# Routing moved into the mixing stage, with slot tables scattered to DRAM instead of one-hot products

## What was changed

The routing of a token tile is done inside the mixing stage, two and three tiles behind it, on VectorE (`route_a`, `route_b`) with the ranks on TensorE (`rank`). Each (token index, weight) pair is scattered by GpSimd, six small indirect DMAs per token tile, into `slot_rows` in DRAM, where each expert has a region of fixed size. In the expert loop the one-hots, the slot matmuls and VectorE's index arithmetic are gone: GpSimd reads a 128 x 2 table per tile from `slot_rows`, once ahead of the gather (`load_g`) and once ahead of the scatter-add (`load_s`), since each has its own pair of buffers. GpSimd's elementwise work for the shared expert moves to VectorE, and weights of expert 2 are loaded as soon as the shared expert's matmuls have read their buffers. The blank table is written to DRAM at the start.

```diff
 GpSimd, mixing stage:
+            def scatter_slots(t, k0, k1):
+                r = slice(0, ROWS[t])
+                for k in range(k0, k1):
+                    pool.indirect_dma_start(out=slot_rows, in_=pairs[r, t, k, :], in_offset=None,
+                                            out_offset=bass.IndirectOffsetOnAxis(ap=dest[r, t, k:k + 1], axis=0),
+                                            bounds_check=slot_bound, oob_is_err=False).then_inc(tab_st, 16)
             for t in range(NT):
+                if t >= LAG:
+                    pool.wait_ge(slots_s, t - LAG + 1)
+                    scatter_slots(t - LAG, 0, TOPK // 2)
                 pool.tensor_tensor(xf(t)[r, :], xf(t)[r, :], tmpf[r, :], ALU.add).then_inc(x1_s, 1)
+                if t >= LAG:
+                    scatter_slots(t - LAG, TOPK // 2, TOPK)
...
 GpSimd, expert loop:
+            slot_v = slot_rows.rearrange("(j p) c -> j p c", p=P)
+            def block_of(i):
+                j = pool.value_load(jtab[0:1, bass.ds(i, 1)], min_val=0, max_val=NE * NT - 1)
+                return slot_v[bass.ds(j, 1)].rearrange("a p c -> (a p) c")
+            def load_g(i, b):
+                pool.dma_start(tabg[b][:, :], block_of(i)).then_inc(tabg_in[b], 16)
+            def load_s(i, b):
+                pool.dma_start(tabs[b][:, :], block_of(i)).then_inc(tabs_in[b], 16)
             def gather(i, b):
-                pool.wait_ge(idx_s, i + 1)
+                pool.wait_ge(tabg_in[b], 8 * (i - b) + 16)
...
             def scatter_add(i, b):
-                pool.wait_ge(added, 16 * (i + 2))
+                pool.wait_ge(tabs_in[b], 8 * (i - b) + 16)
                 pool.wait_ge(yw_s, i + 2)
...
             def tile(i, odd):
                 pool.wait_ge(xt_mm, i + 2)
                 gather(i + AHEAD, 1 - odd)
+                pool.wait_ge(added, 16 * (i + 1))
+                load_s(i, odd)
                 scatter_add(i - 1, 1 - odd)
+                pool.wait_ge(gathered[odd], 8 * (i + 2 - odd) + 16)
+                load_g(i + AHEAD + 1, odd)
...
 ScalarE, expert loop:
             def y_of(i, b):
-                act.wait_ge(slot_col, i + 1)
+                act.wait_ge(tabs_in[b], 8 * (i - b) + 16)
                 act.wait_ge(dn_mm, i + 1)
-                act.activation(yw[b], pair(2), ACT.Copy, scale=wcol[b][:, 0:1]).then_inc(yw_s, 1)
+                act.activation(yw[b], pair(2), ACT.Copy, scale=tabs[b][:, 1:2]).then_inc(yw_s, 1)
...
 VectorE, mixing stage (route_a and route_b hold the former routing, for one token tile):
             for t in range(NT):
+                if t >= 2:
+                    route_a(t - 2)
...
+                if t >= 3:
+                    route_b(t - 3)
...
 VectorE, expert loop:
             def tile(i, odd):
                 act_of(i)
                 xt_rest(i + 1)
-                e = dve.value_load(etab[0:1, bass.ds(i + AHEAD + 1, 1)], min_val=0, max_val=NE - 1)
-                slots(i + AHEAD, 1 - odd)
-                dve.wait_ge(added, 16 * i)
-                slot_columns(i - 1, 1 - odd)
-                one_hot(i + AHEAD + 1, e)
                 rests(i)
...
 TensorE, mixing stage and expert loop:
+            def rank(t):
+                pe.wait_ge(maskb_s, min(t + 1, NT))
...
+                out = rank_at(t)
+                for s in range(min(t + 1, NT)):
+                    ins = pe.matmul(out, (triub if s == t else onesb)[:, :], maskb[:, s, :],
+                                    start=(s == 0), stop=(s == min(t, NT - 1)))
+                ins.then_inc(route_mm, 1)
...
                 act_t(i - 1)
                 expert_in(i, e_in)
                 x_t(i + 1, 1 - odd)
-                slots(i + AHEAD, e_next)
                 expert_out(i - 1, e_out)
...
 SyncE, end of the shared expert:
             for t in range(NT):
+                if t == NT - 2:
+                    sp.wait_ge(shg_mm, NT)
+                    load_gate_up(0, 2)
...
-            sp.wait_ge(shd_mm, NT)
             sp.wait_ge(tables, 1)
-            for b in range(2):
-                sp.wait_ge(gathered[b], 16)
-            load_expert(0, 2)
             load_expert(0, 3)
```

More of the change, by code:

```diff
@@ L148, in build @@
         rbias = sb("rbias", [P, NE])
[L149 to L156, removed]
+        tabg = [sb(f"tabg{b}", [P, 2]) for b in range(2)]
+        tabs = [sb(f"tabs{b}", [P, 2]) for b in range(2)]
+        dest = sb("dest", [P, NT, TOPK], I32)
+        pairs = sb("pairs", [P, NT, TOPK, 2])
+        prod = sb("prod", [P, TOPK, NE])
         lasti = sb("lasti", [1, NE], I32)
@@ L248, in build @@
         outst_k = s_buf(2 * KV).rearrange("p (a n) -> p a n", a=2)
[L251 to L271, removed]
+        score = [g_buf(NE) for _ in range(2)]
+        hit = [g_buf(TOPK * NE).rearrange("p (k e) -> p k e", k=TOPK) for _ in range(2)]
+        maskb = sb("maskb", [P, NT, NE], BF16)
+        sel = g_buf(NE)
+        gm, gs = g_buf(EG), g_buf(EG)
+        top8 = g_buf(8)
+        ixf = [g_buf(8) for _ in range(2)]
+        den, w6, r6 = g_buf(8), g_buf(8), g_buf(8)
+        prod_flat = prod[:, :, :].rearrange("p k e -> p (k e)")
+        tabi = prod_flat[0:1, 0:3 * TAB].bitcast(I32)
+        etab, ftab, jtab = [tabi[:, TAB * k:TAB * (k + 1)] for k in range(3)]
+        assert TOPK * NE >= 3 * TAB
+        g8 = prod_flat[:, 0:NE].rearrange("p (g n) -> p g n", g=EG)
+        above = prod_flat[:, NE:2 * NE].rearrange("p (i j) -> p i j", i=EG)
+        equal = prod_flat[:, 2 * NE:3 * NE].rearrange("p (i j) -> p i j", i=EG)
+        cnt, ntl = prod_flat[:, 0:NE], prod_flat[:, NE:2 * NE]
+        past, pstart = prod_flat[:, 2 * NE:3 * NE], prod_flat[:, 3 * NE:4 * NE]
+        cols = prod_flat[:, 4 * NE:4 * NE + 8]
+        ix8 = sb("ix8", [P, 8], U32)
         tend = sb("tend", [P, NE])
@@ L753, in _ @@
[L753 to L766, removed]
@@ L767, in _ @@
-            ins.then_inc(uz_s, 1)
-            sh_act(NT - 1)
-            gather_bound, add_bound = pool.to_reg(N - 1), pool.to_reg(N + P - 1)
+            for t in range(NT - LAG, NT):
+                pool.wait_ge(slots_s, t + 1)
+                scatter_slots(t, 0, TOPK)
+            gather_bound, add_bound = pool.to_reg(N - 1), pool.to_reg(N + P - 1)
+            slot_v = slot_rows.rearrange("(j p) c -> j p c", p=P)
+            def block_of(i):
+                j = pool.value_load(jtab[0:1, bass.ds(i, 1)], min_val=0, max_val=NE * NT - 1)
+                return slot_v[bass.ds(j, 1)].rearrange("a p c -> (a p) c")
@@ L785, in scatter_add @@
                                         in_=yw[b], in_offset=None, bounds_check=add_bound,
                                         compute_op=ALU.add).then_inc(added, 16)
[L788 to L794, removed]
+            pool.wait_ge(tables, 1)
+            pool.wait_ge(tab_st, 16 * NT * TOPK)
+            load_g(0, 0)
+            load_g(1, 1)
@@ new lines, in _ @@
+            load_s(0, 0)
+            for b in range(2):
+                pool.wait_ge(h2_st[b], 16 * ((NT + 1 - b) // 2))
+                pool.wait_ge(xl_s, NT - 1 + b)
+                pool.memset(xg[b], 0.0).then_inc(uz_s, 1)
+                pool.wait_ge(uz_s, 2 + b)
+                gather(b, b)
+            for i in (2, 3):
+                pool.wait_ge(gathered[i % 2], 16)
+                load_g(i, i % 2)
+                pool.wait_ge(xt_mm, i - 1)
+                gather(i, i % 2)
+            pool.wait_ge(gathered[0], 32)
@@ L968, in sh_silu, with round_gate_up @@
                 act.activation(ups[r, :], bank(2)[r, DE:2 * DE], ACT.Copy).then_inc(shs_s, 1)
+            for t in range(NT):
+                r = slice(0, ROWS[t])
+                if t >= 2:
+                    sigmoid(t - 2)
+                    act.activation(r2[0:1, 0:1], ss2[0:1, 0:1], ACT.Sqrt)
+                if t == NT - 1:
+                    round_x(0)
+                    act.wait_ge(res_s, t)
+                    act.wait_ge(h2a_s, t)
+                    round_x(1)
+                act.wait_ge(mix_mm, t + 1)
+                if t >= 1:
+                    act.wait_ge(h2_s, t)
+                act.activation(junkf[r, :], pair(2 * (t % 2))[r, :], ACT.Square, accum_out=ss1[r, t:t + 1]).then_inc(ssm_s, 1)
+                if t >= 1:
+                    h2t_copy(t - 1)
+                if 1 <= t < 4:
+                    act.wait_ge(wsh_s, 48)
+                    act.activation(sh_hi(t - 1), sh_raw(t - 1), ACT.Copy).then_inc(wsh_hi, 1)
+                act.wait_ge(msm_s, t + 1)
+                act.activation(r1[r, t:t + 1], ss1[r, t:t + 1], ACT.Sqrt).then_inc(sqm_s, 1)
+                if t == NT - 1:
+                    sh_silu(0)
+                act.wait_ge(x1_s, t + 1)
+                act.activation(junkf[r, :], xf(t)[r, :], ACT.Square, accum_out=ss2[r, t:t + 1]).then_inc(ssx_s, 1)
+                act.wait_ge(msx_s, t + 1)
+                act.activation(r2[r, t:t + 1], ss2[r, t:t + 1], ACT.Sqrt).then_inc(sqx_s, 1)
+            def round_gate_up(e):
```

(250 more changed lines are left out.)

226 lines of the change are left out of this document (81 added, 145 removed).

## The computation

```python
scores = jax.nn.sigmoid((h @ w_router).astype(jnp.float32))
sel = scores + router_bias.astype(jnp.float32)
grp = sel.reshape(N, N_EXPERT_GROUPS, N_EXPERTS // N_EXPERT_GROUPS)
group_score = jnp.sum(lax.top_k(grp, 2)[0], axis=-1)
_, gidx = lax.top_k(group_score, TOPK_GROUPS)
...
_, eidx = lax.top_k(jnp.where(emask, sel, -jnp.inf), TOP_K)
wts = jnp.take_along_axis(scores, eidx, axis=-1)
wts = wts / jnp.sum(wts, axis=-1, keepdims=True) * ROUTED_SCALE
...
yb = lax.map(expert_block, (xb, block_e))      # swiglu of one tile of tokens with its expert
y = jnp.zeros((N + 1, D), jnp.float32).at[tok_buf].add(yb.reshape(P, D).astype(jnp.float32) * w_buf[:, None])
...
x = x + gt_m * rmsnorm(mix, norm_gains[1])
h = (rmsnorm(x, norm_gains[2]) * (1 + sc_f) + sh_f).reshape(B * T, D)
ffn = routed_moe(h, ...) + swiglu(h, ws_gate, ws_up, ws_down)
x = x + gt_f * rmsnorm(ffn.reshape(B, T, D), norm_gains[3])
```

## Where the time went without the edit

| | before |
|---|---|
| time, median of 3 runs | 1509.14 us (1503.36 to 1514.18) |
| the profiled execution's own time | 1506.69 us |
| its span | 1504.9 us |
| busy: TensorE, VectorE, ScalarE, GpSimd | 92%, 61%, 42%, 28% |
| chain that ended last: scatter-adds into y_acc | 37% |
| DMA queue of GpSimd (q0) | 24704 packets, 71.27 MB |
| mixing tiles, 310 to 450 us: busy TensorE / GpSimd | 140.00 / 48.57 us |
| expert loop, 560 to 1440 us: busy TensorE / DMA share | 858.47 us / 0.92 |

### Its profile

The page is one execution under the profiler, slowest core; times in us unless marked ns, Lnnn a source line. Parts: engine busy times, 40 slices in busy tenths (PEclk is TensorE's granted clock), DMA queues, the critical chain, the costliest instruction groups (busy, mean ns, idle before and its releaser), DMA issues.

```text
span 1504.9 us, 26039 instructions
## 1 busy us (share of the span) xinstructions
PE 1381.8 (92%) x6360; PEld 917.4 (61%) x6361; DVE 916.4 (61%) x1493; ACT 636.7 (42%) x885; POOL 428.9 (28%) x252
## 2 busy tenths in 40 slices
PE   5999998899997987999999999999999999999960
PEld 1567654545556765676676666776667667677640
DVE  0756676912226845866668675587676566686636
ACT  1400006722224333655456553465555345555523
POOL 2000000012444422333343333332433333323223
PEclk9999998999998988999999999999999999999985
DMA  8934414033215135999989998889999888999876
GB/s 307 324 107 169 145 27 116 1 154 112 98 63 210 43 138 209 343 329 339 320 253 333 357 329 252 273 292 348 349 311 324 220 224 254 291 324 350 273 188 237
DMA packets 86455, 351.26 MB, mean 233 GB/s; under 512 B 12643, under 2 KB 14791, under 8 KB 69748
## 3 DMA queue, kind: packets, MB, share of 16 engines
q1 hardware_dynamic: 61432, 279.39, 49.5%
q0 software_dynamic: 24704, 71.27, 21.2%
q10 hardware_dynamic: 284, 0.16, 0.1%
HBM read 307.02 MB, written 62.19 MB: 245 GB/s over the span
## 4 chain that ended last, share of the span: by engine, by line
PE 44%; DMA 39%; issue 6%; DVE 4%; ACT 3%; SPq 2%; POOL 1%; POOLq 1%; ACTq 0%; DVEq 0%
DMA y_acc<-arena,idxs 37%; PE ps L1592 8%; PE ps L1501 7%; PE ps L1725 6%; PE ps L1622 5%; PE ps L1623 5%; PE ps L1624 5%; PE ps L1704 2%; DMA arena<-h_rows,idxg 1%; SPq L537 1%; PE ps L1506 1%; PE ps L1476 1%; DMA arena<-in_x_prompt_dram 1%; ACT arena L891 1%; DVE arena L1156 1%
## 5 line engine op out<-in xcount | busy, mean ns | idle before, releaser
L487 DVE TENSOR_TENSOR lo_ring<-raw,hi_gate_up (+1 forms) x128 | 287.7, 2289 | 45.7 <-issue 29.5
L1725 PE MATMUL ps<-raw,aT 128*128 x664 | 307.3, 606 | 2.6 <-issue 1.5
L784 POOL DMA_INDIRECT y_acc<-arena,idxs x83 | 163.4, 1969 | 450.4 <-DMA y_acc<-arena,idxs 382.1
L1622 PE MATMUL ps<-hi_gate_up,xTh 128*128 x664 | 268.6, 405 | 9.7 <-DVE xTl L1363 9.3
L1623 PE MATMUL ps<-lo_ring,xTh 128*128 x664 | 262.5, 395 | 0.0
L1624 PE MATMUL ps<-hi_gate_up,xTl 128*128 x664 | 261.4, 394 | 0.0
L959 ACT ACTIVATE hi_gate_up<-raw (+1 forms) x128 | 237.9, 1906 | 54.6 <-issue 41.1
L1725 PEld LDWEIGHTS ps<-raw,aT 128*128 128x128 f32 x664 | 120.0, 190 | 123.9 <-issue 123.8
L776 POOL DMA_INDIRECT arena<-h_rows,idxg x86 | 151.4, 1760 | 152.5 <-DVE idxg L1346 114.2
L1622 PEld LDWEIGHTS ps<-hi_gate_up,xTh 128*128 128x128 f32 x664 | 125.8, 189 | 37.6 <-issue 13.6
L1363 DVE TENSOR_TENSOR xTl<-ps,xTh 128x1024 fp32r<-128x1024 f32 x84 | 102.8, 1224 | 67.2 <-ACT xTh L1019 62.8
(11 more groups left out here) (249 smaller groups left out, 1592.0 us busy)
## 6 DMA issues: line engine op xcount, KB each, us to landing
raw<-in_w_gate_dram SPq DMA_DIRECT2D x64, 1024.0 KB
raw<-in_w_up_dram SPq DMA_DIRECT2D x64, 1024.0 KB
raw<-in_w_down_dram SPq DMA_DIRECT2D x64, 1024.0 KB
arena<-in_w_ada_dram SPq DMA_DIRECT2D x32, 512.0 KB, 6.0
arena<-in_w_ada_dram SPq DMA_DIRECT2D x4, 2048.0 KB, 19.7
arena<-in_x_prompt_dram SPq DMA_DIRECT2D x16, 512.0 KB, 9.0
x_rows<-arena SPq DMA_DIRECT2D x8, 512.0 KB, 2.8
h_rows<-arena SPq DMA_DIRECT2D x8, 512.0 KB, 2.6
```

Source lines behind the costliest of these rows:

```text
L487: return eng.tensor_tensor(lo_of(e, m), raw_of(e, m), hi_of(e, m).bitcast(F32), ALU.subtract)
L784: pool.indirect_dma_start(out=y_acc, out_offset=bass.IndirectOffsetOnAxis(ap=idxs[b][:, 0:1], axis=0), in_=yw[b], in_offset=None, bounds_c ...
L1622: pe.matmul(out, at_h[:, k, :], w_h, start=first, stop=False)
L1725: ins = pe.matmul(bank(2 + half), aT[:, k, :], down[:, k, 512 * half:512 * half + 512], start=(k == 0), stop=(k == KF - 1))
```

## Measured

New time over old: 1.1204, so slower.

| | before | changed |
|---|---|---|
| time, median | 1511.66 us (1499.29 to 1528.06, 10 runs) | 1701.28 us (1675.51 to 1717.31, 10 runs) |
| ratio to before | | 1.1204, 95% interval 1.1142 to 1.1266 |
| span of the profiled execution | 1504.9 us | 1728.3 us |
| first and last scatter-add issued | 591.7 and 1460.8 us | 582.8 and 1683.1 us |
| mean distance of the 83 scatter-adds | 10.60 us | 13.42 us |

The chip has a faster and a slower state, and the ratios with their intervals compare executions in the faster one alone, so the loss by ratio is 12.0% where the two medians, taken over all runs, lie 12.5% apart.

A forecast was written before the change was run, and what follows sets the result against it. It took the expert loop as bound by GpSimd's chained scatter-adds, with TensorE close (about 10.3 us per tile). Net 1.8 us times 83 is 150 us; less 20 at the seam, +130: 1635 us, range 1490 to 1720.

The forecast's parts named there:

- The queue is served in order: Expert loop, GpSimd's queue: a table load issued behind a scatter-add lands after it; no size of its own.
- The rival: Expert loop: table loads overtake the scatter-add's packets, the gather stays hidden, 1480 us; faster by over 1% had chance 0.20.
- The link: Expert loop, one scatter-add to the next: gather's and second load's issues lengthen it from about 10.5 to 12.9 us.
- Plus 0.5 us for 256 small packets: Expert loop, per tile: the two added table loads' 256 tiny packets add some 0.5 us to the scatter-add distance.
- Less 1.2 us per link: Expert loop: a slower loop loads the DMA engines less, taking about 1.2 us off each scatter-add distance.
- The seam between mixing and loop: Between mixing stage and expert loop: routing removed there and the late load of the second expert pair, credited 20 us.
- the small scatters in the mixing stage: Mixing stage: 54 small scatters while GpSimd is a third busy and TensorE full; nothing charged.
- The removed one-hots and slot products: Expert loop, per tile: 1.42 us on VectorE and 0.2 us in TensorE's chain go; neither holds the scatter chain.
- The second load's issue: Expert loop: issue of the scatter-add's table load, 0.57 us, comes after the gather's issue and before the next scatter-add.
- the relief: Expert loop: the about 1.2 us taken off per scatter-add distance because a slower loop loads the DMA engines less.

## Looking back

### Why the prediction was right

It said 1635 us in a range of 1490 to 1720, slower by 130 us; the kernel took 1701.28 us against 1511.66 us, slower by 190 us. The main cause is the one it named. A 1 KB table that the next gather needs is loaded on GpSimd's queue behind the scatter-add in flight; it lands in 9.3 us in the median instead of 2.0 us, and the gather, once hidden behind the scatter-add, now stands between two of them. The mean distance of scatter-adds grew from 10.60 to 13.42 us in the profiled execution, and by an estimate from the medians to about 13.0 us. With that one load moved ahead of the scatter-add, and all else left in place, the kernel took 1554.61 us, where the kernel before took 1518.47 us in the same series. With one such load and its wait added to the kernel before, that one took 1666.28 us, and 1518.92 us with the load but without the wait.

- *The queue is served in order.* Right, as far as these loads go: each of the 82 loads of a gather's table that were issued behind a scatter-add landed 0.16 us or more after it. The Trainium skill, page "DMA: Bandwidth & Descriptors", section "Two DMAs through the same engine are not ordered", says that within one queue of one DMA engine descriptors start in order, though a later one may complete before an earlier one has written. The measured landings agree with the first half; no run here shows the second. The rival, that a small load overtakes the scatter-add, fell with them; its 1480 us lay outside the range that was stated.
- *The link, the distance of two scatter-adds, grows by 2.4 us for the issues of the gather and of the second load.* Right: the stretch from a landing to the next scatter-add grew from 1.19 to 3.65 us in the mean, by 2.46 us.
- *Plus 0.5 us for 256 small packets.* Too much: the added 1 KB load raised the queue's packets from 24704 to 27360 in 83 tiles, 32 per load and not 128, and 83 of them that no gather waited for cost nothing (ratio 0.9993).
- *Less 1.2 us per link, as a slower loop loads the DMA engines less.* This is the term that was most mis-sized. The DMA share of the loop did fall, from 0.93 to 0.78, but the scatter-add's landing was 10.4 us in the median after 10.1 us, and 9.72 us in the mean after 9.37 us. In the kernel before with the one load and its wait, at a share of 0.82, the median was lower (9.3 us) and the mean again was not (9.58 us). Why the landings didn't shorten isn't shown. 1.2 us times 83 is 100 us.
- *The seam between mixing and loop gains 20 us, the small scatters in the mixing stage cost nothing.* The first scatter-add came only 8.9 us earlier. The last matmul of the output projection in the mixing stage started at 455.9 us instead of 445.4 us, so from there on 19 us were gained, and 10.5 us had been lost up to there. TensorE was busy for 147.85 us from 305 to 457 us, and before for 140.77 us from 305 to 446 us, so most of these 10.5 us went with more TensorE work, to which the ranks belong; the prediction had no term for it. Whether the 54 scatters cost anything wasn't tried.
- *The removed one-hots and slot products don't hold the chain.* Nothing speaks against it: VectorE's busy time in the loop fell by 180 us, and the kernel with the table loaded early, which has neither, was still 2.8% slower than the one before. Taking them out alone wasn't tried.
- *The second load's issue lies on the link.* Right in kind: with such a load alone put there in the kernel before, the next scatter-add started 2.15 us after the landing instead of 0.85 us, and the kernel lost 1.4%.

The sum has small slips of its own: 12.9 + 0.5 - 1.2 is 12.2 us, 1.7 us above 10.5 and not 1.8, and the row of the router load has 0.58 us, not 0.57. Its errors partly cancel, and that is luck: the relief took off 100 us too much and the packets added 42 us too much. With neither, and with 9 us for the seam, the sum is 2.4 times 83 less 9, 190 us, which is what lies between the medians; that is closer than its terms are known, since the mean landing grew by 0.35 us in the profiled execution.

Three other explanations fall as the main cause. GpSimd's added work as such isn't it: with the table loaded early GpSimd was 509 us busy, after 524 us, and the loss shrank from 12.0 to 2.8%. Nor is it ScalarE's wait for the other table: with that table loaded ahead of the gather its wait fell from 529 to 267 us, and the kernel took 1749.69 us. Nor is it the work moved within the shared expert's and the mixing stage, since the changed kernel is 8.9 us ahead at its first scatter-add. The lower granted clock (0.90 in the loop, 1.00 before) came with TensorE's idle time, 198 us in the loop after 19 us; with the table loaded early TensorE was idle for 70 of 919 us, and the clock was 0.96. How much of the loss the clock itself carried wasn't measured apart.

### What to carry to other kernels

A tiny load can be as slow as what lies ahead of it in its queue (9.3 instead of 2.0 us here): issue it before the large transfer, not behind it, above all when the next large transfer is made to wait for it. Whether another engine's queue would have served as well wasn't tried. Where serial read-modify-write transfers set the pace, look at the instructions between one landing and the next issue; each of them is paid once per link, and whatever was issued while a transfer was in flight stops being free once it needs a result from behind that transfer. Taking work off an engine with slack (180 us of VectorE here) didn't pay for a wait added to the chain.

### What the runs showed of the hardware that I had not expected

- A load of 128 partitions by 8 bytes counts 32 packets, and one of them per tile on a DMA system busy at a share of 0.93 cost nothing measurable.
- The issue of such a load took 1.15 to 1.20 us on GpSimd in the median directly behind a scatter-add, and 0.56 to 0.61 us elsewhere.
- A loop with a DMA share of 0.78 instead of 0.93 did not make the scatter-adds land sooner (10.4 against 10.1 us in the median, 9.72 against 9.37 us in the mean); at a share of 0.82 the median was 9.3 us and the mean 9.58 us.
